# Expert weights in one 256-column fp32r product a token, four tokens behind each weight piece

## The edit

The number of u groups between whose pieces weights are formed goes from 8 to 16, and with it the early groups from 17 to 25. Behind each piece four tokens are done in place of eight. The softmax weight is split into a leading part that fits fp32r and a rest; the second key's one-hot row is multiplied by each, and the two rows stand side by side, so that a token takes one fp32r product of 128 stationary and 256 moving columns. ScalarE copies the product with the leading parts out of PSUM, VectorE adds the product with the rests to it, and ScalarE stores the sum one piece later. TensorE's next burst waits for that sum. The exponential of the choice is taken two pieces earlier.

```diff
-W_GROUPS = SEQ // 32
+W_GROUPS = SEQ // 16
 EARLY = EARLY_TOP + W_GROUPS + 1
...
-    oh = at("oh", [P, 2, 2, 8, P], F32, A + 24 * K)
-    wst = at("wst", [P, 2, 8, P], F32, A + 16 * K)
+    oh1 = at("oh1", [P, 2, 4, P], F32R, A + 24 * K)
+    oh2 = at("oh2", [P, 2, 4, 2, P], F32R, A + 28 * K)
+    whi = at("whi", [P, SEQ], F32R, A + 50 * K)
+    wst = at("wst", [P, 2, 4, P], F32, A + 16 * K)
...
+    weight_parts = ps[:, 4:6, :].rearrange("p b (t e n) -> p (b t) e n", t=2, e=2)
...
             def choice_exp(s):
-                if s == 0:
+                if s == 2:
                     act.wait_ge(sem("wexp_in"), 1)
...
-            early_group(EARLY_TOP - 2, 0, lambda s: None)
-            early_group(EARLY_TOP - 1, 1, choice_exp)
+            early_group(EARLY_TOP - 2, 0, choice_exp)
+            early_group(EARLY_TOP - 1, 1, lambda s: None)
...
+            def weights_out(n, v):
+
+                act.wait_ge(sem("weights_mm"), n + 1)
+                if not isinstance(n, int) or n >= 2:
+                    act.wait_ge(sem(f"w_st{v}"), 8 * (n - v))
+                nc.scalar.copy(wst[:, v], weight_parts[:, :, 0]).then_inc(sem("weights_out"), 1)
+
+            def store_weights(n, v):
+
+                act.wait_ge(sem("w_sum"), n + 1)
+                rows = slice(4 * n, 4 * n + 4) if isinstance(n, int) else bass.ds(4 * n, 4)
                 act.dma_start(w_d[rows].rearrange("t (a b) -> a t b", b=N_KEYS), wst[:, v]).then_inc(sem(f"w_st{v}"), 16)
 
+            def weights_by(n, v):
+                weights_out(n, v)
+                if not isinstance(n, int) or n >= 1:
+                    store_weights(n - 1, 1 - v)
...
             for s in range(4):
                 round_piece(Q_PEER + EARLY, s)
+                if s == 0:
+                    store_weights(SEQ // 4 - 1, 1)
...
+            rests = ps[:, 7, SEQ:2 * SEQ]
+            step(V.tensor_copy(whi[:], picksT[:, 2]))
+            step(V.tensor_tensor(rests, picksT[:, 2], whi[:].bitcast(F32), ALU.subtract))
+            step(V.tensor_copy(picksT[:, 2], whi[:].bitcast(F32)))
...
+                V.tensor_tensor(oh2[:, v, :, 0], row, second, ALU.is_equal)
+                V.tensor_tensor(oh1[:, v], row, first, ALU.is_equal).then_inc(sem("one_hots_raw"), 1)
+                dve.wait_ge(sem("one_hots_raw"), n + 1)
+                chosen = oh2[:, v, :, 0].bitcast(F32)
+                V.tensor_tensor(oh2[:, v, :, 1], chosen, rest, ALU.mult).then_inc(sem("one_hots_lo"), 1)
+                dve.wait_ge(sem("one_hots_lo"), n + 1)
+                V.tensor_tensor(oh2[:, v, :, 0], chosen, weight, ALU.mult).then_inc(sem("one_hots"), 1)
+
+            def weights_sum(n, v):
+                dve.wait_ge(sem("weights_out"), n + 1)
+                V.tensor_tensor(wst[:, v], wst[:, v], weight_parts[:, :, 1], ALU.add).then_inc(sem("w_sum"), 1)
...
                 pe.wait_ge(sem("one_hots"), n + 1)
                 if not isinstance(n, int) or n >= 1:
-                    pe.wait_ge(sem("weights_out"), n)
-                for k in range(8):
-                    ins = T.matmul(ps[:, 4 + k // 4, P * (k % 4):P * (k % 4) + P], oh[:, v, 0, k],
-                                   oh[:, v, 1, k], start=True, stop=True)
+                    pe.wait_ge(sem("w_sum"), n)
+                for k in range(4):
+                    ins = T.matmul(ps[:, 4 + k // 2, SEQ * (k % 2):SEQ * (k % 2) + SEQ], oh1[:, v, k],
+                                   oh2[:, v, k].rearrange("p e b -> p (e b)"), start=True, stop=True)
                 ins.then_inc(sem("weights_mm"), 1)
```

More of the change, by code:

```diff
@@ L149 @@
     "picks_tr": "PE: turned", "one_hots_raw": "DVE: one-hot rows",
-    "one_hots": "DVE: and weighted", "weights_mm": "PE: eight tokens' dense weights", "weights_out": "ACT: out of PSUM",
+    "one_hots_lo": "DVE: times the weights' rests", "one_hots": "DVE: and times their leading parts",
+    "weights_mm": "PE: four tokens' dense weights, both parts", "weights_out": "ACT: leading parts out of PSUM",
+    "w_sum": "DVE: rests added to them",
     "w_st0": "DMA: even batches in DRAM", "w_st1": "DMA: odd batches in DRAM",
@@ L496, in _ @@
             for u in range(2):
-                pool.wait_ge(sem(f"w_st{u}"), 16 * (SEQ // 16))
+                pool.wait_ge(sem(f"w_st{u}"), 16 * (SEQ // 8))
             pool.wait_ge(sem("hid_st"), 16 * (EARLY - 1))
@@ L927, in weights_out @@
                 act.dma_start(w_d[rows].rearrange("t (a b) -> a t b", b=N_KEYS), wst[:, v]).then_inc(sem(f"w_st{v}"), 16)
+            def weights_by(n, v):
+                weights_out(n, v)
+                if not isinstance(n, int) or n >= 1:
+                    store_weights(n - 1, 1 - v)
             for u in range(2):
-                early_group(EARLY_TOP + u, u, lambda s: weights_out(2 * u + s // 2, s % 2, u == 0 and s < 2))
+                early_group(EARLY_TOP + u, u, lambda s: weights_by(4 * u + s, s % 2))
@@ L931, in _ @@
             with act.Fori(EARLY_TOP // 2 + 1, (EARLY - 1) // 2) as m:
                 for u in range(2):
-                    early_group(2 * m + u, u,
-                                lambda s: weights_out(4 * m + (2 * u + s // 2 - 2 * EARLY_TOP), s % 2, False))
+                    early_group(2 * m + u, u, lambda s: weights_by(8 * m + (4 * u + s - 4 * EARLY_TOP), s % 2))
             def peer_hi(b, u):
@@ L1632, in _ @@
             dve.wait_ge(sem("picks_tr"), 1)
[L1634 to L1645, removed]
@@ L1647, in _, with one_hots @@
-            one_hots(0, 0, True)
-            one_hots(0, 1, True)
-            with dve.Fori(1, SEQ // 16) as i:
+            rests = ps[:, 7, SEQ:2 * SEQ]
+            step(V.tensor_copy(whi[:], picksT[:, 2]))
+            step(V.tensor_tensor(rests, picksT[:, 2], whi[:].bitcast(F32), ALU.subtract))
+            step(V.tensor_copy(picksT[:, 2], whi[:].bitcast(F32)))
+            def one_hots(n, v):
+                if not isinstance(n, int) or n >= 2:
+                    dve.wait_ge(sem("weights_mm"), n - 1)
+                tok = slice(4 * n, 4 * n + 4) if isinstance(n, int) else bass.ds(4 * n, 4)
+                row = iota[:].rearrange("p (o b) -> p o b", o=1).to_broadcast([P, 4, P])
+                first, second, weight = (picksT[:, e, tok].rearrange("p (t o) -> p t o", o=1).to_broadcast([P, 4, P])
+                                         for e in range(3))
+                rest = rests[:, tok].rearrange("p (t o) -> p t o", o=1).to_broadcast([P, 4, P])
+                V.tensor_tensor(oh2[:, v, :, 0], row, second, ALU.is_equal)
[5 more added lines that the diff above has]
+                V.tensor_tensor(oh2[:, v, :, 0], chosen, weight, ALU.mult).then_inc(sem("one_hots"), 1)
@@ L1650, in _ @@
+            def weights_sum(n, v):
+                dve.wait_ge(sem("weights_out"), n + 1)
+                V.tensor_tensor(wst[:, v], wst[:, v], weight_parts[:, :, 1], ALU.add).then_inc(sem("w_sum"), 1)
+            one_hots(0, 0)
+            one_hots(1, 1)
+            weights_sum(0, 0)
+            with dve.Fori(1, SEQ // 8) as i:
                 for v in range(2):
-                    one_hots(i, v, False)
+                    one_hots(2 * i + v, v)
+                    weights_sum(2 * i + (v - 1), 1 - v)
@@ L1653, in peer_mul @@
+            weights_sum(SEQ // 4 - 1, 1)
             def peer_mul(g, u, hidden, used):
@@ L1677, in _ @@
             V.memset(y[:], 0.0).then_inc(sem("y_sum"), 2)
-            dve.wait_ge(sem("weights_mm"), SEQ // 8)
+            dve.wait_ge(sem("weights_mm"), SEQ // 4)
             dve.wait_ge(lo_done, 4 * (Q_PEER + EARLY))
@@ L2250, in first_turn @@
                 if s == 2:
-                    pe.wait_ge(sem("weights_out"), SEQ // 8)
+                    pe.wait_ge(sem("w_sum"), SEQ // 4)
                     peer_turn(0)
```

## The computation

```python
e = (jnp.take_along_axis(i1, ic // PEER_TOPK, axis=-1) * PEER_N_KEYS
     + jnp.take_along_axis(i2, ic % PEER_TOPK, axis=-1))
w = jax.nn.softmax(vs, axis=-1).astype(h.dtype)
...
    ug = jnp.take(u, ex, axis=0)
    act = jax.nn.gelu(jnp.einsum('thkd,td->thk', ug, hx)) * wx
    vg = jnp.take(vt, ex, axis=0)
    return jnp.einsum('thk,thkd->td', act, vg)
```

## Baseline

| what | value |
|---|---|
| median of 3 runs (lowest to highest) | 3498.85 us (3495.52 to 3499.11) |
| profiled execution: its own time, its span | 3494.47 us, 3492.9 us |
| granted TensorE clock, mean of the span | 0.994 |
| TensorE busy, of the span | 3424.5 us (98%) |
| VectorE, ScalarE, GpSimd busy | 2244.0, 1395.4, 478.5 us |
| TensorE busy from 2162 to 2390 us (weights are formed) | 228.0 of 228 us, granted clock 1.00 |
| in the same stretch: VectorE, ScalarE, GpSimd busy | 110.7, 98.2, 146.0 us |
| TensorE busy from 2780 to 3440 us (u and v alternate) | 660.0 of 660 us |
| VectorE, one-hot rows, one operation of 128x1024 | 1.218 us |
| DMA, dense weights to DRAM, issue to landing, min/median/max | 3.2/3.3/5.2 us |

### Its profile

One profiled execution on the slowest core, in us unless ns is written; L12 is line 12 of the kernel. 1 busy time (PEld: TensorE's weight loads), 2 busy tenths in 40 slices (PEclk: granted clock), 3 DMA queues, 4 the chain that ended last, 5 costly groups with the idle time before them and its releaser, 6 DMA issues.

```text
span 3492.9 us, 41870 instructions
## 1 busy us (share of the span) xinstructions
PE 3424.5 (98%) x15760; PEld 2822.4 (81%) x15760; DVE 2244.0 (64%) x2053; ACT 1395.4 (40%) x1077; POOL 478.5 (14%) x293
## 2 busy tenths in 40 slices
PE   8999999999999999999998999999999999999997
PEld 7888888878887888788777888888888888888886
DVE  7664546788877887764575493445666655555555
ACT  6343433343333333433544334444333333333332
POOL 0000005200000000100000287663000000000000
PEclk9999999999999999999999999999999999999999
DMA  7555557788888887644444456777666565555552
GB/s 266 194 185 185 189 191 253 295 315 314 323 298 305 313 315 288 233 181 143 160 182 170 172 216 219 235 234 270 222 223 230 197 223 203 203 196 201 204 199 89
DMA packets 148932, 789.14 MB, mean 226 GB/s; under 512 B 14316, under 2 KB 47356, under 8 KB 61656
## 3 DMA queue, kind: packets, MB, share of 16 engines
q1 hardware_dynamic: 85680, 610.47, 48.2%
q0 software_dynamic: 25840, 145.80, 11.4%
q10 hardware_dynamic: 37312, 31.46, 2.8%
HBM read 751.96 MB, written 35.71 MB: 226 GB/s over the span
## 4 chain that ended last, share of the span: by engine, by line
PE 89%; DVE 5%; ACT 3%; issue 3%; DMA 1%; DVEq 0%; ACTq 0%; SPq 0%; POOLq 0%
PE ps L1744 27%; PE ps L1746 27%; PE ps L1745 27%; PE ps L1772 2%; ACT hi L530 2%; PE ps L2235 2%; DVE adaacc L1259 1%; DMA adaraw<-in_w_ada 1%; DVE lo L993 1%; PE ps L1938 1%; DVE y L1674 0%; PE ps L1874 0%; PE ps L1851 0%; PE ps L2060 0%; DVE hTl L1001 0%
## 5 line engine op out<-in xcount | busy, mean ns | idle before, releaser
L530 ACT CAST hi<-raw 128x2048 fp32r<-128x2048 f32 x576 | 1100.0, 1910 | 1861.5 <-PE ps L1746 1847.7
L993 DVE TENSOR_TENSOR lo<-raw,hi 128x2048 fp32r<-128x2048 f32 x500 | 1145.1, 2291 | 876.0 <-ACT hi L530 862.8
L1744 PE MATMUL ps<-hi,hTh 128*128 128x512 f32 x3008 | 1189.7, 396 | 4.5 <-DVE hTl L1001 4.5
L1746 PE MATMUL ps<-hi,hTl 128*128 128x512 f32 x3008 | 1173.5, 390 | 0.0
L1745 PE MATMUL ps<-lo,hTh 128*128 128x512 f32 x3008 | 1172.6, 390 | 0.0
L1744 PEld LDWEIGHTS ps<-hi,hTh 128*128 128x128 f32 x3008 | 566.2, 188 | 127.3 <-issue 8.6
L1746 PEld LDWEIGHTS ps<-hi,hTl 128*128 128x128 f32 x3008 | 565.5, 188 | 119.1
L1745 PEld LDWEIGHTS ps<-lo,hTh 128*128 128x128 f32 x3008 | 566.2, 188 | 113.2
L1744 PE MATMUL ps<-hi,pactTh 128*128 128x512 f32 x1024 | 403.0, 394 | 7.5 <-DVE pactTl L1667 4.6
L1746 PE MATMUL ps<-hi,pactTl 128*128 128x512 f32 x1024 | 399.8, 390 | 0.0
L1745 PE MATMUL ps<-lo,pactTh 128*128 128x512 f32 x1024 | 399.5, 390 | 0.0
(11 more groups left out here) (347 smaller groups left out, 2279.7 us busy)
## 6 DMA issues: line engine op xcount, KB each, us to landing
raw<-in_w_peer SPq DMA_DIRECT2D x256, 1024.0 KB, 4.8
raw<-in_w_ffn SPq DMA_DIRECT2D x132, 1024.0 KB, 6.3
adaraw<-in_w_ada POOLq DMA_DIRECT2D x96, 1024.0 KB, 6.8
raw<-in_w_first SPq DMA_DIRECT2D x88, 1024.0 KB, 4.8
raw<-in_w_second SPq DMA_DIRECT2D x72, 1024.0 KB, 4.8
raw<-in_w_merge SPq DMA_DIRECT2D x28, 1024.0 KB, 5.6
w_scratch<-wst ACTq DMA_DIRECT2D x32, 512.0 KB, 3.3
wc<-w_scratch POOLq DMA_DIRECT2D x32, 512.0 KB, 4.7
```

The source lines that it names most:

```text
L530: nc.scalar.copy(hi[:, s, :], raw[:, s, :]).then_inc(hi_done, 1)
L993: V.tensor_tensor(lo[:, s, :], raw[:, s, :], hi[:, s, :].bitcast(F32), ALU.subtract).then_inc(lo_done, 1)
L1744: T.matmul(out, th[stat], hi[:, s, cut], start=start, stop=False)
L1746: return T.matmul(out, tl[stat], hi[:, s, cut], start=False, stop=stop)
```

## Measured

New time over old: 0.9957, so close to no change.

| | before | changed |
|---|---|---|
| median (lowest to highest) of 5 runs | 3498.85 us (3495.52 to 3499.30) | 3483.31 us (3479.74 to 3489.13) |
| profiled execution: own time, span | 3494.47, 3492.9 us | 3481.93, 3480.4 us |
| TensorE busy | 3424.5 us | 3402.8 us |
| GpSimd busy | 478.5 us | 632.2 us |

The ratio is 0.9957, with a 95% interval of 0.9946 to 0.9969: faster by 15.5 us, where 28 us were forecast. The time lies just outside the range of 3464 to 3483 us.

A forecast was written before the change was run, and what follows sets the result against it. The prediction took TensorE to bound the kernel and summed -28.6 (bursts) - 1.7 (choice) + 1.3 (early down stage) + 1 (last store) = -28.0 us, giving 3471 us, range 3464 to 3483.

The forecast's parts named there:

- The main cause of the gain: Bursts while expert weights are formed: 57.6 us become 29.0 us, so 28.6 us leave TensorE's path.
- The hand-over: TensorE to ScalarE to VectorE and back: off the path; if each of 64 bursts waited 1 us, about 3535 us.
- The wait of 1.7 us for the choice: TensorE's wait for the choice: the earlier exponential removes it, 1.7 us less.
- the first turn: The last store leaves one cast later, costing about 1 us at the first turn.
- An early group: Early down stage: its sums hold TensorE 2.6 us in sixteen groups, so eight more cost about 1.3 us.
- A burst: Behind each weight piece: a 256-column product streams in 0.113 us, so four tokens cost 0.45 us.
- A new stationary load of 128 columns: In the bursts: expected to stay hidden; if its 188 ns shows, bursts take 48 us, leaving a gain near 9 us.

The follow-up runs named there:

- a run with the same code up to that point: The changed kernel with VectorE adding a down piece's product to y before forming the next piece's rest, in the early down stage: 3470.29 us.
- one with longer bursts and the same late store: The changed kernel with the four products of each burst issued twice over, same result: a single run, 3505.76 us.
- a run whose loads were issued 8.1 us ahead: The changed kernel with the last store sent early and the first two groups' hidden values loaded ahead of the wait for the weights: 3482.10 us.

## Review

### Why the prediction had the way right and the size wrong

**The main cause of the gain was forecast.** TensorE bounds this part of the kernel, and one 256-column fp32r product a token in place of two float32 passes takes work off it. Bursts of eight tokens at 1.80 us, 32 of them, became bursts of four at 0.50 us, 64 of them: 57.6 us became 32.0 us. That 25.6 us is the gain; all other terms together take 10.6 us of it back, and the medians, 3498.85 and 3483.31 us, differ by 15.5 us.

**The hand-over stayed off the path, as forecast.** A burst waits for a copy on ScalarE and a sum on VectorE. The profile lists no wait of TensorE in the 380 us of bursts, and the copy of 0.58 us ends 3.5 us before ScalarE's next cast is released. The wait of 1.7 us for the choice went away, too, as forecast; by the casts it gave 1.9 us.

**The step that failed most: the first turn, priced at 1 us, cost 8.4 us.** At this turn, the switch from early u groups to their v groups, weights and hidden values are read back from DRAM before TensorE can go on. The prediction put about 1 us for the last store leaving one cast later, and gave no time for that store or for the loads behind it. Before, the loads were issued 9.3 us before TensorE was ready for the turn (2395.85 us; the piece ahead of the last burst ended at 2387.05 us, and 2387.05 + 1.80 + 3 x 5.44 = 2405.17 us), and they had landed at most 8.1 us later. In the changed kernel they were issued 4.0 us before (2551.07 us, and TensorE stood idle from 2555.06 us). Of the 5.3 us of lead that were lost, 4.0 us come from the store, which was issued later and took 6.2 us, and 1.3 us from the shorter last burst, which brings TensorE there sooner. The loads then took 9.7 us, with the DMA engines 97% busy while TensorE stood idle. TensorE waited 7.1 us in place of 0.2, and the other 1.4 us or so went into slower products behind the wait, at a granted clock of 0.50, the lower level of 1.2 GHz.

With the last store sent at once and the first group's loads ahead of the second's, the loads left 8.3 us before TensorE was ready and took 9.2 us; the wait was 2.4 us, the stretch 6.2 us shorter, and the kernel took 3477.84 us. The wait isn't fixed: a run with the same code up to that point had 4.2 us, and one with longer bursts and the same late store 0.2 us. So the later issue is part of the loss, and the length of the loads is the other part: 7.0 us in the first of these two runs, at most 6.3 us in the second, and up to 11.0 us in a run whose loads were issued 8.1 us ahead and which waited 4.3 us. What sets that length was not settled; it was 9.2 us with the second group's two loads held back.

The Trainium skill's page "DMA: Bandwidth & Descriptors", section "Rules for kernel authors", says that transfers issued from different engines run on the same 16 DMA engines and interleave. The trace agrees as far as it shows this: over the 6.2 us of ScalarE's last store the engines' busy share was 1.02, with SyncE's weight pieces in flight beside it. In the run with longer bursts the share was 0.91 over the same store, which took 3.2 us, so a high busy share doesn't by itself tell how long a transfer takes.

The Trainium skill's page "TensorE: Matmul & The Clock Gate", section "Loop structure matters more than you think", says that a long wait for a DMA between products lets TensorE's clock drop. The trace agrees: after the wait of 7.1 us the granted clock was 0.50, and with the wait cut to 2.4 us it stayed at 1.00.

**An early group was priced at 0.16 us and costs 0.51 us.** The prediction scaled the 2.6 us that the view of waits lists for sixteen groups, and came to 1.3 us for eight more. By the casts it is 4.1 us, three times as much: such a group takes 23.18 us, its products 4 x 5.44 + 0.91 = 22.67 us. With sixteen u groups under the weights and the float32 bursts otherwise as before, a group took 23.18 us as well, and the kernel 3503.72 us against 3498.66 us for the kernel before, measured beside it (ratio 1.0011, 1.0001 to 1.0020); that interval alone would also hold the predicted 1.3 us. The cause is a chain: the end of a piece releases its slot's cast (1.91 us), then the rest (2.29 us), then the sum of that piece's product (1.22 us), 5.42 us and the hand-overs, and TensorE needs that sum 5.44 us later. With the sum put ahead of the rest a group took 22.67 us and the changed kernel 3470.29 us.

The view of waits listed a third of this. TensorE's records last 0.39 us at a step of 0.227 us, so a gap of up to 0.16 us hides under the record before it. At one such place in the changed kernel two products start 0.58 us apart: 0.20 us of the loss are listed, 0.16 us are hidden, and the next start, 0.33 us later, adds another 0.1 us.

**A burst was 0.05 us longer than forecast.** The prediction took half the step of a 512-column product, 0.113 us. With each product issued twice the burst grew by 0.48 us, so a 256-column product costs 0.120 us here; 64 bursts at 0.50 and not 0.453 us are 3.0 us.

The three misses, 7.4 us at the first turn, 2.8 us for the early groups and 3.0 us in the bursts, make 13.2 us, and the choice gave 0.2 us more than forecast, beside 12.3 us between the forecast of 3471 us and the median; the rest is within the spread of the runs.

### What to carry to other kernels

Size a stage by the distance of an instruction that every step has, not by the listed waits alone: small gaps between pipelined products show only there. When a change shortens TensorE's part and sends a result later, work out for each place that consumes it how long before TensorE's arrival the transfer is issued, before and after, and don't take a transfer's time over from another stage: here a store of half the size took longer (a median of 5.7 us, against 3.3 us). When work is moved into another stage, price a step of that stage by its period, and look for a chain over the slower engines that is about as long as the step.

### What the runs showed of the hardware

A product of 128 stationary and 256 moving columns in fp32r cost 0.120 us, one of 512 columns 0.227 us. A new stationary load of 128 columns, 188 ns by its record, for every 256-column product didn't show.

The sixteen passes of a float32 burst, of 128 columns each, took 1.70 us from the first start to the start of the next product (2386.85 to 2388.55 us), 0.106 us a pass, and that first fp32r product behind them stepped at 0.31 us in place of 0.227. Behind an fp32r burst the first product stepped at 0.23 us. So about 0.1 us of the 1.80 us of each float32 burst lay behind its products.

After the waits of 3.4, 4.2, 4.3 and 7.1 us at the first turn the granted clock fell to 0.50, and products of 512 columns stepped at 0.43 us; after the one of 2.4 us it stayed at 1.00.

A store of 256 KB took a median of 5.7 us to land, one of 512 KB 3.3 us in the kernel before and 4.9 us in the run with sixteen groups under float32 bursts. So size alone doesn't set a store's time here; what does was not isolated.
